# The order of VectorE's bias products and sums in a fused attention pipeline

**Profiler page.** One profiled execution on the slowest core, in us unless ns is written; L12 is line 12 of the kernel. 1 busy time (PEld: TensorE's weight loads), 2 busy tenths in 40 slices (PEclk: granted clock), 3 DMA queues, 4 the chain that ended last, 5 costly groups with the idle time before them and its releaser, 6 DMA issues.

```text
span 2307.1 us, 32530 instructions; the slowest of 8 cores (2300.3 to 2307.1 us)
## 1 busy us (share of the span) xinstructions
PE 2108.6 (91%) x11296; PEld 1031.6 (45%) x11296; DVE 1127.3 (49%) x1647; ACT 928.2 (40%) x1275; POOL 186.6 (8%) x201
## 2 busy tenths in 40 slices
PE   5888777999999999999988887789999999999998
PEld 1554533444444444444445555334444444444444
DVE  3677776556431221125855777755554222221276
ACT  4577687435231001112655776854343110011132
POOL 4110000000100000000130100000101000000000
PEclk8999999999999999999999999999999999999999
DMA  8641331455626302621253431323746442053113
GB/s 226 112 67 47 58 92 19 55 74 110 92 38 86 46 1 27 88 37 28 75 122 82 60 65 30 92 37 55 128 55 92 60 55 37 1 67 48 19 32 142
DMA packets 238904, 153.36 MB, mean 66 GB/s; under 512 B 88539, under 2 KB 216699, under 8 KB 238715
## 3 DMA queue, kind: packets, MB, share of 16 engines
q0 software_dynamic: 152240, 85.01, 28.9%
q1 hardware_dynamic: 86508, 66.28, 9.8%
HBM read 211.07 MB, written 21.00 MB: 101 GB/s over the span
## 4 chain that ended last, share of the span: by engine, by line
PE 77%; ACT 7%; DVE 7%; issue 6%; DMA 2%; ACTq 0%; DVEq 0%; SPq 0%; POOLq 0%
PE ps L1338 26%; PE ps L1234 13%; PE ps L1351 13%; PE ps L1313 4%; PE ps L1363 4%; PE ps L1324 4%; PE ps L1302 3%; PE ps L1284 3%; PE ps L1245 2%; ACT G L1459 2%; DVE YP L1587 2%; PE ps L1224 1%; DVE YP L1612 1%; ACT YP L1452 1%; PE ps L1372 1%
## 5 line engine op out<-in xcount | busy, mean ns | idle before, releaser
L1338 PE MATMUL ps<-hT,ring 128*128 128x512 bf16 x2816 | 608.8, 379 | 0.0
L1234 PE MATMUL ps<-hT,ring 128*128 128x512 bf16 x1856 | 493.7, 393 | 23.6 <-DVE hT L1521 9.5
L1338 PEld LDWEIGHTS ps<-hT,ring 128*128 128x128 bf16 x2816 | 275.5, 98 | 332.3
L1478 ACT ACTIVATE scr<-ps 128x512 f32<-128x512 f32 x176 | 95.6, 594 | 629.5 <-PE ps L1338 629.5
L1669 DVE TENSOR_TENSOR G<-ps,scr 128x512 bf16<-128x512 f32 x176 | 113.4, 686 | 465.3 <-PE ps L1338 465.3
L1452 ACT ACTIVATE YP<-ps 128x1024 bf16<-128x1024 f32 x252 | 256.8, 1019 | 200.8 <-PE ps L1284 200.5
L1351 PE MATMUL ps<-G,YP 128*128 128x512 bf16 x1408 | 305.2, 379 | 0.0
L1234 PEld LDWEIGHTS ps<-hT,ring 128*128 128x128 bf16 x1856 | 180.5, 100 | 208.2 <-issue 48.0
L1302 PE MATMUL ps<-YP,G 128*128 128x128 bf16 (+2 forms) x1272 | 161.2, 260 | 76.6 <-DVE YP L1587 65.0
L1351 PEld LDWEIGHTS ps<-G,YP 128*128 128x128 bf16 x1408 | 137.8, 98 | 166.1
L1587 DVE TENSOR_TENSOR YP<-YP,Ebuf 128x1024 bf16<-128x1024 bf16 x252 | 171.7, 685 | 18.4 <-ACT YP L1452 18.1
(11 more groups left out here) (94 smaller groups left out, 1865.7 us busy)
## 6 DMA issues: line engine op xcount, KB each, us to landing
ring<-w_in POOLq DMA_DIRECT2D x42, 512.0 KB, 8.9
X<-x SPq DMA_DIRECT2D x16, 1024.0 KB, 16.4
YP<-w_ffn_down POOLq DMA_DIRECT2D x8, 1408.0 KB, 18.7
ring<-w_ffn_gate POOLq DMA_DIRECT2D x20, 512.0 KB, 7.6
ring<-w_ffn_up POOLq DMA_DIRECT2D x20, 512.0 KB, 9.3
ring<-w_out POOLq DMA_DIRECT2D x8, 1024.0 KB, 10.6
xscr<-X SPq DMA_DIRECT2D x8, 1024.0 KB, 4.5
X<-xscr SPq DMA_DIRECT2D x8, 1024.0 KB, 13.8
```

Source lines behind the costliest of these rows:

```text
L1234: mm = e.matmul(psb[bank["b"]][:, :], lhsT=it["lhsT"], rhs=it["rhs"], start=(k == 0), stop=(k == 7))
L1338: mm = e.matmul(psb[bank["b"]][:, :], lhsT=it["W"][:, wi, k, it["mi"] * 128:(it["mi"] + 1) * 128], rhs=hc(k, n), start=(k == 0), stop=(k = ...
L1478: e.activation(out=scr[it["ris"][n]][:, :], in_=psb[bank["b"]][:, :], func=AF.Silu).then_inc(sem[bank["free"][0]], 1)
```

**Starting point.**

| what | value |
|---|---|
| time, median of 3 runs | 2309.51 us (2308.89 to 2311.26) |
| profiled execution, its own time | 2308.61 us |
| span of the slowest core (core 3) | 2307.1 us |
| TensorE matmul busy | 2108.6 us (91%) |
| VectorE busy | 1127.3 us (49%) |
| ScalarE busy | 928.2 us (40%) |
| granted TensorE clock, mean of core 3 | 0.973 |
| bias product L1587 | 252 of 685 ns |
| exponential L1452 | 252 of 1019 ns |

**Computes.**

```python
h = rmsnorm(x)
q,k,v for branch A (8 heads of 64) and branch B (8 query, 2 key/value heads), gates ga, gb = split(h @ w_in)
q, k = rmsnorm per head                      # mean square over 64 features
ya = three dilated window attentions (128,1), (512,4), (2048,16), joined by their softmax denominators
yb = window attention, +-128 tokens, with a sink logit per head
     # scores + T5 relative bias -> exp -> sum
x += (sigmoid(ga) * (ya @ W_A) + sigmoid(gb) * (yb @ W_B)) @ W_out     # "merge"
x += SwiGLU(rmsnorm(x))                      # width 2816
x += sigmoid(rmsnorm(x) @ W_pg) * (p[layer] @ W_pp)
```

**Patch.** The bias product of pair g is put in the plan after the fill and the queued work of slot g and ahead of the sums of pair g-1; before, it was put at the start of slot g+1, so behind those sums. At most one mean-square matmul is issued per slot. The units of the first segment are reordered so that the keys and queries come early and half of the values last. The projections' fill is spread over 38 instead of 34 shares for the first three pairs of heads. The merge of the first half begins at step 48 of branch B instead of step 54.

```diff
         def issue_stats(upto):
-            while to_stat and to_stat[0]["at"] < upto:
+            if to_stat and to_stat[0]["at"] < upto:
...
-                if g > 0:
-                    put("mult", w=before)
                 run_queue(act_q, act_credit, 1.3)
                 fill.run(rate)
                 issue_stats(slot[0])
                 run_queue(dve_q, dve_credit, sts[0]["spare"])
+                if g < len(pairs):
+                    put("mult", w=w)
                 if g > 0:
                     for st in before["sts"]:
...
-            s0 = []
-            for a_, b_ in zip(ku + qu, vu):
-                s0 += [a_, b_]
+            s0 = [ku[0], vu[0], ku[1], ku[2], vu[1], ku[3], qu[0], vu[2], qu[1], qu[2], vu[3], qu[3]] + vu[4:]
...
                 for st in ps_:
-                    st["fill"] = tot / 34.0
+                    st["fill"] = tot / (38.0 if c < 3 else 34.0)
...
-            first8 = 2 * 2 + 7 * 6 + 8
+            first8 = 2 * 2 + 7 * 6 + 2
```

**Forecast.** TensorE sets the pace in the two attention stretches through a chain of waits, the largest for the bias product. The terms -45 - 4 - 2 + 9 = -42 us give 2267 us, range 2246 to 2294.

**Outcome.** The edit saved 1.4% of the run time.

The changed kernel takes 2275.89 us (median; 2275.16 to 2279.63) against 2310.17 us: ratio 0.9855, 95% interval 0.9838 to 0.9872, so it is 33.5 us faster by the ratio. It is inside the forecast range and 9 us above the forecast.

A forecast was written before the change was run, and what follows sets the result against it.

The forecast's parts named there:

- The feeding: Projection work in the attention stretches: slower fill and one mean-square matmul per pair take perhaps 4 of 18.2 us waiting for squares.
- The wait for the product: TensorE's value matmuls in the attention stretches: 70% of their 65.0 us waiting for the bias product goes, -45 us.
- The exponential as the next limit: Score matmuls in the attention stretches: their 21.6 us waiting for ScalarE's exponential grow by an estimated 9 us.
- The earlier merge: Three pairs before merging: 3.3 us TensorE idle per layer filled, about 1 us per layer left at the other end, -2 us.
- The way to the other side: Attention pairs: product delays sums, output banks and denominators; 0.5 us on each of 126 pairs, half the waits go, about 2340 us.

**Why the prediction was right in sign and range, and where its steps failed.**

**The main cause.** Two parts make the gain of 33.5 us, and they were argued as one. With VectorE's bias product moved ahead of the preceding pair's sums and nothing else, the kernel was 12.7 us faster (about 16 us in the two of its three executions in which all cores ran at about the same clock). With the dense fill spread over more pairs (and the new order of its units and the limit on mean squares), and the order as before, it was 15.0 us faster. With both and the merge begun late it was 34.0 us faster, as fast as the full change. The order takes mainly waits away: alone, it made TensorE 13.2 us less idle and its matmuls 4.6 us shorter. The feeding gives mainly clock: alone, it made TensorE 4.6 us less idle and its matmuls 10.7 us shorter. The third part, beginning the merge of the two branches earlier, gave nothing.

**The wait for the product.** The forecast took 70% of the 65.0 us that the value matmuls waited for the bias product. The wait fell to 19.4 us, by 45.6 us, so this size was right. The step that failed is the next one, that a wait removed is time off the end: with the order alone the wait fell as far (by 44.2 us, to 20.8 us), and the kernel gained only 12.7 us, at most about 16 us. The waits of the scores for the exponential to empty their PSUM banks rose from 21.6 to 38.0 us, those of the mean-square matmuls from 18.2 to 22.4 us, and 8.1 us of waits for output banks came up. TensorE, which no longer waited for the product, now arrived before ScalarE was done, which was busy for 73% and 72% of the two attention stretches in that kernel.

**The exponential as the next limit.** Its waits were to grow by 9 us; in the full change they grew by 10.2 us (21.6 to 31.8). The size was right in the full change and too small for the order alone, 16.4 against 9 us. Adding the better spread fill to the new order, with the merge begun late, brought these waits from 38.0 down to 33.4 us. That TensorE then has other work while the exponential runs fits this, but no run shows it apart.

**The feeding.** Spreading the fill and limiting the mean-square matmuls was valued at 4 us, taken from the 18.2 us that these matmuls wait for the squares. Measured alone the feeding is worth 15.0 us, and only 3.5 us came off those waits (to 14.7 us); in the full change they are 20.6 us, and the limit of one mean-square matmul per slot by itself gave a ratio of 1.0002. What the forecast missed is that the old fill had run out where a pair of heads ends. At the first of these ends TensorE waited 3.96 us in five waits within 8 us and then ran three dense matmuls in 1.48 us instead of 0.81 us; with the new feeding it waited 1.61 us and ran them in 0.81 us. How the 15.0 us divide between the wider spread and the new order of the units stays open.

**The clock.** The sum had no term for it, and it was the largest: of the 33.0 us between the two profiled spans, 18.8 us are the same 11296 matmuls taking less time, mainly by the clock, and 14.2 us are less idle time. The mean granted clock rose from 0.973 to 0.983 on the slowest cores. TensorE's two levels are 2.4 and 1.2 GHz. Falls to the lower one stood behind runs of short waits, as the five waits above, but also behind single longer ones: in the merge of the kernel before, behind one wait of 4.63 us, three dense matmuls took 1.44 us instead of 0.81 us. The Trainium skill, page "TensorE: Matmul & The Clock Gate", section "HAM oscillation — how this bites in real kernels", describes a matmul kernel that falls back to the half rate in every round of its loop, because TensorE waits about 3 to 5 us for a transfer between two bursts of matmuls. This trace agrees that the half rate comes back again and again where TensorE waits between bursts: the clock before is 0.93 and 0.94 in the two attention stretches and 1.00 from 480 to 1100 us, where TensorE is busy 618 of 620 us. The waits are shorter here: the five above are of 0.33 to 2.20 us, and none is for a transfer.

**The earlier merge.** It was to be worth 2 us: 3.3 us of waits filled per layer, less a loss at the other end, where the fill runs out sooner. Alone it cost 5.5 us; on top of the other parts it is worth nothing (ratios 0.9855 with it and 0.9853 without). The loss at the other end was undersized. In the first layer, on the same core, the output matmuls began 5.3 us sooner and the FFN 4.3 us later: TensorE waited 3.8 us under the last pairs of branch B, where it had not waited at all before, and ran at half clock behind that.

**The way to the other side.** The forecast took the sums, which now stand behind the product, for something that nobody waits for at once. Its worst case was that the product holds them up, that ScalarE and the output banks wait for them, and that the kernel ends at 2340 us. That happens, small. Value matmuls wait for output banks for 9.2 us in 8 waits, and not at all before. ScalarE's logarithms wait for sums (L1603) for 9.2 us in 13 waits, 2.5 us in 6 before. Of the 42 waits of the scores for the exponential, 5 with 2.9 us at most stand directly behind such a wait of ScalarE (2 of 24 with 0.9 us before), so little of their growth comes this way. The worst case was also priced on 126 pairs, which is one layer; there are 252 bias products, so 0.5 us for each would have been 126 us and not 63 us. The timeline of the changed kernel shows one wait for a bank:

```profile
256.03 2.40 DVE L1610 TENSOR_TENSOR YP<-X,G 64x512 bf16<-64x512 f32 x2
256.46 0.61 PE L1300 MATMUL ps<-YP,G 128*128 128x128 bf16 x8
...
258.09 1.02 ACT L1450 ACTIVATE YP<-ps 128x1024 bf16<-128x1024 f32 x1
258.45 0.69 DVE L1585 TENSOR_TENSOR YP<-YP,Ebuf 128x1024 bf16<-128x1024 bf16 x1
259.06 1.28 DVE L1594 COPY X<-ps 128x512 f32<-128x512 f32 x2
260.06 0.24 PEld L1300 LDWEIGHTS ps<-YP,G 128*128 128x128 bf16 x4 [2.12 <-issue]
260.09 0.79 PE L1300 MATMUL ps<-YP,G 128*128 128x128 bf16 x8 [1.66 <-DVE X L1594]
```

The copies of the preceding sums (L1594) stand behind the product, both output banks are taken, and the value matmuls wait 1.66 us. The product adds 0.69 us to that; the copies were held up longer by two final products of an earlier group (L1610), which took VectorE until 258.43 us. It hits the steps of the widest dilation, where each step is a group of its own and frees its bank only by such a copy.

**How near the total was.** The forecast of 42 us against 33.5 us was near in part by luck, as its errors cancelled: 45 us for waits that gave far less, nothing for the clock, and 4 us for a feeding worth 15 us.

**What to carry to other kernels.**

When an engine waits in short gaps, price a reordering by what the wait turns into on the next engine, not by the wait itself, and add a term for TensorE's clock: here it was more than half of the gain. A metered fill of independent matmuls has to reach the last step of the chain it hides; where it ran out early here, each step paid the bare latency and half clock followed. Beginning a stage sooner was worth nothing here, as it moved the starved steps from its start to its end.

**What the runs showed of the hardware.**

The size of the clock's part was not expected. In the starved stretch at 140 to 148 us of the kernel before, five waits of 0.33 to 2.20 us, none long, stood ahead of the fall to half clock, after which 8 score matmuls took 1.06 us instead of 0.61 us. With the new feeding and the old order a single wait of 1.61 us at the same place was followed by dense matmuls at full speed (three in 0.81 us). But the length of a wait does not tell what follows: in the same kernel, 10 us later, a wait of 1.94 us, with none over 0.34 us in the 8 us ahead of it, was followed by half clock (two dense matmuls in 1.06 us instead of 0.59 us).
